# Hyena's transform on half odd frequencies: upper input frequencies folded from the lower ones by VectorE, the direct term's product on ScalarE

**Profiler page.** The page is one execution under the profiler, slowest core; times in us unless marked ns, Lnnn a source line. Parts: engine busy times, 40 slices in busy tenths (PEclk is TensorE's granted clock), DMA queues, the critical chain, the costliest instruction groups (busy, mean ns, idle before and its releaser), DMA issues.

```text
span 1801.1 us, 37283 instructions
## 1 busy us (share of the span) xinstructions
PE 1745.2 (97%) x13784; PEld 1649.4 (92%) x13784; DVE 1230.7 (68%) x2017; ACT 983.3 (55%) x1368; POOL 12.8 (1%) x20
## 2 busy tenths in 40 slices
PE   7999999999999999999999999999999999899997
PEld 7999999888999987569999999999999876799997
DVE  6887666587766587888666578766566665577654
ACT  4467744365775444216774446775444644467742
POOL 0000200000000000000000000000000000000000
PEclk9999999999999998999999999999999999999999
DMA  6567664433766454205666455657454431256661
GB/s 208 167 200 225 185 221 137 154 106 104 245 186 218 156 160 130 69 1 156 195 188 210 144 170 183 197 182 239 156 172 151 135 134 59 82 163 187 185 214 67
DMA packets 79545, 290.15 MB, mean 161 GB/s; under 512 B 9739, under 2 KB 12140, under 8 KB 79340
## 3 DMA queue, kind: packets, MB, share of 16 engines
q1 hardware_dynamic: 79468, 289.12, 51.0%
HBM read 288.03 MB, written 1.05 MB: 161 GB/s over the span
## 4 chain that ended last, share of the span: by engine, by line
PE 85%; DVE 9%; ACT 2%; issue 2%; DVEq 0%; DMA 0%; SPq 0%; ACTq 0%
PE bank L522 24%; PE bank L524 24%; PE bank L523 24%; DVE wlo L1489 2%; PE bank L813 2%; PE bank L754 1%; PE bank L800 1%; DVE conv_cv L1597 1%; DVE rinv L1495 1%; PE bank L909 1%; ACT whi L1102 1%; PE bank L1005 1%; PE bank L1015 1%; PE bank L978 1%; PE bank L743 0%
## 5 line engine op out<-in xcount | busy, mean ns | idle before, releaser
L522 PE MATMUL bank<-xh,whi 128*128 128x256 f32 (+1 forms) x2736 | 776.3, 284 | 8.0 <-DVE wlo L1489 7.7
L523 PE MATMUL bank<-xl,whi 128*128 128x256 f32 (+1 forms) x2736 | 771.3, 282 | 0.0
L524 PE MATMUL bank<-xh,wlo 128*128 128x256 f32 (+1 forms) x2736 | 770.7, 282 | 0.0
L1102 ACT CAST whi<-raw 128x1024 fp32r<-128x1024 f32 (+1 forms) x490 | 538.3, 1099 | 362.4 <-PE bank L524 323.5
L1489 DVE TENSOR_TENSOR wlo<-raw,whi 128x1024 fp32r<-128x1024 f32 (+1 forms) x491 | 629.8, 1283 | 4.8 <-ACT whi L1102 2.7
L522 PEld LDWEIGHTS bank<-xh,whi 128*128 128x128 f32 x2736 | 517.8, 189 | 25.8 <-DVE wlo L1489 14.4
L524 PEld LDWEIGHTS bank<-xh,wlo 128*128 128x128 f32 x2736 | 518.4, 189 | 0.0
L523 PEld LDWEIGHTS bank<-xl,whi 128*128 128x128 f32 x2736 | 515.1, 188 | 1.1 <-issue 1.0
L522 PE MATMUL bank<-ffn_hh,whi 128*128 128x256 f32 x880 | 246.7, 280 | 0.0
L524 PE MATMUL bank<-ffn_hh,wlo 128*128 128x256 f32 x880 | 246.7, 280 | 0.0
L523 PE MATMUL bank<-ffn_hl,whi 128*128 128x256 f32 x880 | 245.8, 279 | 0.0
(11 more groups left out here) (327 smaller groups left out, 2047.8 us busy)
## 6 DMA issues: line engine op xcount, KB each, us to landing
raw<-in_w SPq DMA_DIRECT2D x414, 512.0 KB, 3.6
raw<-in_w SPq DMA_DIRECT2D x80, 704.0 KB, 4.2
att_bias<-in_bias SPq DMA_DIRECT2D x4, 512.0 KB, 5.5
hy_w<-in_filt_w SPq DMA_DIRECT2D x8, 256.0 KB, 5.1
hy_decay<-in_decay SPq DMA_DIRECT2D x4, 512.0 KB, 4.4
mla_uq<-in_uq SPq DMA_DIRECT2D x1, 1152.0 KB, 5.0
x<-in_xT SPq DMA_DIRECT2D x1, 1024.0 KB, 5.9
out<-x SPq DMA_DIRECT2D x8, 128.0 KB, 2.0
```

What stands on the lines that cost most here:

```text
L522: pe.matmul(ps, whi[:, slot, wc], hi[:, k, cols], start=first, stop=False)
L523: pe.matmul(ps, whi[:, slot, wc], lo[:, k, cols], start=False, stop=False)
L524: mm = pe.matmul(ps, wlo[:, slot, wc], hi[:, k, cols], start=False, stop=last)
L1102: nc.scalar.copy(whi[:, p % RING, 0:k * P], raw[:, p % RING, 0:k * P]).then_inc(panel_hi, 1)
```

**Old kernel.**

| | before |
|---|---|
| median of 3 runs, us | 1801.72 (1796.35 to 1802.8) |
| profiled execution's own time, us | 1802.91 |
| its span, us | 1801.1 |
| PE busy, us (share) | 1745.2 (97%) |
| DVE busy, us (share) | 1230.7 (68%) |
| ACT busy, us (share) | 983.3 (55%) |
| mean granted TensorE clock | 0.989 |

**Computes.**

```python
def long_conv(u, n):
    uf = u.astype(jnp.float32)
    y = jnp.fft.irfft(jnp.fft.rfft(uf, n=2 * seq, axis=1) * h_freq[:, n], n=2 * seq, axis=1)[:, :seq]
    return (y + uf * f_skip[n].astype(jnp.float32)).astype(u.dtype)

z = x1 * long_conv(v, 0)
z = x2 * long_conv(z, 1)
return z @ w_out
```

**Patch.** The frequencies are shifted by a half, so that no frequency 0 and no middle one needs a row of its own: the one-row `middle` matmul, its copy, the `edges` copies and the memset in `multiply` go. The values are turned by even and odd steps, so that the tables of the filter (`hdft`) serve the input too. For the 128 lower frequencies the even and the odd steps' parts are still added up in PSUM (four matmuls). For the 128 upper ones TensorE makes only twice the odd steps' part (two matmuls in place of four), ScalarE copies it to SBUF (`odd_parts`), and VectorE subtracts it from the lower frequencies (two more operations in `multiply`, after the lower half's product). The product of the direct term moves from VectorE (line 1823) to ScalarE (`skip`), into four buffers instead of two. A table of 2 x 512 columns gives way to one of 256 columns.

```diff
-                            ("H", [P, 2, 5, HC], F32), ("frY", [P, 4, HC], F32),
-                            ("fdft", [P, 2, 2 * SEQ], F32), ("hdft", [P, 4 * P + 4], F32), ("idft", [P, 4, SEQ], F32),
+                            ("H", [P, 2, 4, HC], F32), ("frY", [P, 4, HC], F32), ("far", [P, 2, HC], F32),
+                            ("twice", [P, 2 * P], F32), ("hdft", [P, 4 * P], F32), ("idft", [P, 4, SEQ], F32),
...
+    skipped = [up[:, 0, 0:SEQ], up[:, 1, 0:SEQ], silu[:, 0, 0:SEQ], silu[:, 1, 0:SEQ]]
...
-                    if n >= 2:
-
-                        pe.wait_ge(hs["Y"], 2 * (n - 2) + r + 1)
+                    if n >= 2 and r == 0:
+
+                        pe.wait_ge(hs["folded"], n - 1)
...
-            def filter_spectra(n, which=range(5)):
+            def filter_spectra(n, which=range(4)):
 
                 for i in which:
-                    part, r = ((0, 0), (0, 1), (1, 0), (1, 1), (0, 0))[i]
-                    if i >= 3:
-                        pe.wait_ge(hs["even"], 2 * n + i - 2)
-                    rows = slice(0, P if i < 4 else 1)
-                    pe.matmul(spectrum_bank(n, i)[rows, :], hy["hdft"][:, i * P:i * P + rows.stop],
-                              filter_parts(n)[part][:, r, :], start=True, stop=True).then_inc(hs["Hps"], 1)
+                    if i == 3:
+                        pe.wait_ge(hs["even"], 2 * n + 1)
+                    pe.matmul(spectrum_bank(n, i)[:], hy["hdft"][:, i * P:(i + 1) * P],
+                              filter_parts(n)[i // 2][:, i % 2, :], start=True, stop=True).then_inc(hs["Hps"], 1)
 
             def turn(u):
 
-                pe.wait_ge(hs["middle"], max(u + 1, 2))
-                pe.wait_ge(hs["inv"], max(u + 1, 2))
                 if u == 0:
                     pe.wait_ge(hs["wings"], 2)
                 if u >= 2:
+                    pe.wait_ge(hs["even"], 2 * u + 2)
+                    pe.wait_ge(hs["inv"], u + 1)
                     pe.wait_ge(hs["z"], HJ * (u - 1))
                 for r in range(2):
                     for j in range(HJ):
                         mm = pe.transpose(turn_bank(u, r)[:, j * P:(j + 1) * P],
-                                          hy["z"][:, HJ * (u % 2) + j, r * P:(r + 1) * P], ident)
+                                          hy["z"][:, HJ * (u % 2) + j, r:SEQ:2], ident)
...
-                for i, f in enumerate((0, 2, 1, 3)):
+                for part in range(2):
                     for r in range(2):
-                        mm = pe.matmul(bank[4 + f][:], hy["fdft"][:, r, f * P:(f + 1) * P], turned_values(u)[:, r, :],
-                                       start=r == 0, stop=r == 1)
-                    if i % 2:
-                        mm.then_inc(hs["U"], 1)
+                        mm = pe.matmul(bank[4 + 2 * part][:], hy["hdft"][:, (2 * part + r) * P:(2 * part + r + 1) * P],
+                                       turned_values(u)[:, r, :], start=r == 0, stop=r == 1)
+                mm.then_inc(hs["U"], 1)
+                for part in range(2):
+                    mm = pe.matmul(bank[5 + 2 * part][:], hy["twice"][:, part * P:(part + 1) * P],
+                                   turned_values(u)[:, 1, :], start=True, stop=True)
+                mm.then_inc(hs["U"], 1)
...
-            def even_parts(n, with_middle=True):
+            def even_parts(n):
                 act.wait_ge(hs["norm"], n + 1)
                 for part in range(2):
-                    act.wait_ge(hs["Hps"], 5 * n + 2 * part + 1)
+                    act.wait_ge(hs["Hps"], 4 * n + 2 * part + 1)
                     nc.scalar.copy(hy["H"][:, n % 2, 2 * part + 1, :],
                                    spectrum_bank(n, 2 * part)[:]).then_inc(hs["even"], 1)
-                if with_middle:
-                    middle_part(n)
-
-            def middle_part(n):
-                act.wait_ge(hs["Hps"], 5 * n + 5)
-                nc.scalar.copy(middle, spectrum_bank(n, 4)[0:1, :]).then_inc(hs["middle"], 1)
-
-            def edges(n):
-
-                H = hy["H"][:, n % 2]
-                act.wait_ge(hs["wings"], n + 1)
-                act.wait_ge(hs["middle"], n + 1)
-                link(nc.scalar.copy(H[:, 4, :], H[:, 0, :]))
-                link(nc.scalar.copy(H[0:1, 4, :], H[0:1, 1, :]))
-                nc.scalar.copy(H[0:1, 1, :], middle).then_inc(hs["H"], 1)
 
             def turned(u):
                 act.wait_ge(hs["turned"], u + 1)
                 nc.scalar.copy(turned_values(u)[:, 0, :], turn_bank(u, 0)[:])
                 nc.scalar.copy(turned_values(u)[:, 1, :], turn_bank(u, 1)[:]).then_inc(hs["ut"], 1)
+
+            def skip(u):
+
+                act.wait_ge(hs["inv"], 1)
+                if u:
+                    act.wait_ge(hs["z"], HJ * u)
+                for j in range(HJ):
+                    cc = HJ * (u % 2) + j
+                    e = nc.scalar.activation(skipped[j], hy["z"][:, cc, :], ACT.Identity, bias=0.0,
+                                             scale=v("c_skip", u // 2 * C + cc))
+                e.then_inc(hs["skip"], 1)
+
+            def odd_parts(u):
+
+                act.wait_ge(hs["U"], 2 * u + 2)
+                if u:
+                    act.wait_ge(hs["Y"], 2 * u)
+                nc.scalar.copy(hy["far"][:, 0, :], bank[5][:])
+                nc.scalar.copy(hy["far"][:, 1, :], bank[7][:]).then_inc(hs["odd"], 1)
 
             tap = first_taps(PH["in2"], 0, 4)
             for p in range(4, 24):
...
                 if p in (5, 14):
                     magnitudes_of(p // 14)
                 elif p in (9, 17):
-                    even_parts(p // 17, False)
-                elif p in (10, 18):
-                    middle_part(p // 18)
-                elif p in (12, 20):
-                    edges(p // 20)
+                    even_parts(p // 17)
                 if p == 21:
                     turned(0)
+                elif p == 22:
+                    odd_parts(0)
+            skip(0)
             for u in range(3):
                 if u:
+                    odd_parts(u)
                     even_parts(u + 1)
                 turned(u + 1)
-                if u:
-                    edges(u + 1)
                 if u < 2:
                     magnitudes_of(u + 2)
+                skip(u + 1)
+            odd_parts(3)
...
-                dve.wait_ge(hs["H"], n + 1)
-                link(V.memset(H[0:1, 2, :], 0.0))
+                dve.wait_ge(hs["wings"], n + 1)
+                far = hy["far"]
                 for f in range(2):
-                    dve.wait_ge(hs["U"], 2 * n + f + 1)
-                    ur, us = bank[4 + f][:], bank[6 + f][:]
-                    hc, hsn, hx = H[:, f, :], H[:, 2 + f, :], H[:, 4 if f == 0 else 1, :]
+                    if f == 0:
+                        dve.wait_ge(hs["U"], 2 * n + 1)
+                        ur, us = bank[4][:], bank[6][:]
+                    else:
+                        dve.wait_ge(hs["odd"], n + 1)
+                        V.tensor_tensor(far[:, 0, :], bank[4][:], far[:, 0, :], ALU.subtract)
+                        V.tensor_tensor(far[:, 1, :], far[:, 1, :], bank[6][:], ALU.subtract).then_inc(hs["folded"], 1)
+                        dve.wait_ge(hs["folded"], n + 1)
+                        ur, us = far[:, 0, :], far[:, 1, :]
+                    hc, hsn = H[:, f, :], H[:, 2 + f, :]
                     V.tensor_tensor(Yv[:, f, :], ur, hc, ALU.mult)
                     link(V.tensor_tensor(hy["t1"][:], us, hsn, ALU.mult))
                     link(V.tensor_tensor(Yv[:, f, :], Yv[:, f, :], hy["t1"][:], ALU.subtract))
-                    V.tensor_tensor(Yv[:, 2 + f, :], us, hx, ALU.mult)
+                    V.tensor_tensor(Yv[:, 2 + f, :], us, hc, ALU.mult)
                     link(V.tensor_tensor(hy["t1"][:], ur, hsn, ALU.mult))
                     V.tensor_tensor(Yv[:, 2 + f, :], Yv[:, 2 + f, :], hy["t1"][:], ALU.add).then_inc(hs["Y"], 1)
...
-                    t = up[:, j % 2, 0:SEQ]
-                    z = hy["z"]
-                    link(V.tensor_scalar(t, z[:, cc, :], v("c_skip", order * C + cc), None, ALU.mult))
+                    t, z = skipped[j], hy["z"]
+                    dve.wait_ge(hs["skip"], n + 1)
...
-    order = np.concatenate([np.arange(P), [P], SEQ - np.arange(1, P)])
+    order = np.concatenate([np.arange(P), SEQ - 1 - np.arange(P)]) + 0.5
     steps = np.concatenate([np.arange(0, SEQ, 2), np.arange(1, SEQ, 2)])
     w = 2 * np.pi * np.outer(t, order) / NFFT
-    alt = np.where(np.arange(SEQ) % 2, -1.0, 1.0)
-    fcos, fsin = np.cos(w), np.sin(w)
     we, wo = w[0::2, 0:P], w[1::2, 0:P]
-    odd = np.sin(wo)
-    odd[:, 0] = np.sin(np.pi / 2 * t[1::2])
-    hdft = np.zeros((P, 4 * P + 4), f)
-    hdft[:, 0:4 * P] = np.concatenate([np.cos(we), np.cos(wo), np.sin(we), odd], 1)
-    hdft[:, 4 * P] = np.cos(np.pi / 2 * t[0::2])
-    fsin[:, 0] = alt
-    fdft = np.concatenate([fcos, fsin], 1).astype(f).reshape(2, P, -1).transpose(1, 0, 2)
```

(47 more changed lines are left out.)

**Predicted.** The prediction took TensorE as the whole program's limit, with VectorE nearly as full in Hyena; +3.7 us for the fold, less about 1.8, at most 1.0 and at most 1.1, made about -0.2: 1801.5 us, range 1797 to 1805.

**Outcome.** The edit hardly moved the run time (+0.46%).

| | before | after |
|---|---|---|
| median, us | 1800.68 (1796.35 to 1803.14, 6 runs) | 1809.09 (1806.09 to 1810.67, 6 runs) |
| ratio after / before, 95% interval | | 1.0046 (1.0036 to 1.0055) |
| profiled execution's own time, us | 1802.91 | 1806.09 |
| its span, us | 1801.1 | 1804.3 |
| PE busy, us (share) | 1745.2 (97%) | 1737.7 (96%) |

The kernel became slower by 8.4 us, 0.46%: outside the forecast range of 1797 to 1805 us, though still under the half per cent that bounded "the same". Each engine's busy time moved the way that the diff says (TensorE's by 7.5 us less, not by the about 11 us of work that it lost, as part of the rest ran slower); what moved the time is the clock at which TensorE ran.

A forecast was written before the change was run, and what follows sets the result against it.

The forecast's parts named there:

- TensorE and VectorE take turns in Hyena: In Hyena's four units the engines alternate; TensorE loses about 11 us of work, but little of it reaches the end.
- The price of the fold on the path to the transforms back: Hyena's units 0 to 3: VectorE's two extra operations cost +1.4, +0.1, +0.8 and +1.4 us, +3.7 us in all.
- The one-row matmuls of the first two filters (middle rows): Between weight panels, where TensorE is full: dropping the first filters' two middle rows gives about -1.8 us.
- ScalarE's edge copies of the filter: Unit 0 of Hyena: these copies no longer hold up the turned values, at most -1.0 us.
- VectorE's shorter last loop: End of Hyena: VectorE can split the output projection's next panel sooner, at most -1.1 us.
- The sum is about -0.2 us: the saved matmuls become waits.: Whole kernel: the fold's +3.7 us against gains of about 1.8, at most 1.0 and at most 1.1 us.
- The strongest case for a slower end: ScalarE's in-order queue delays the odd copies, VectorE idles 2 to 2.5 us more per unit: 1811 us; slower: chance 0.03.

**Why the prediction was wrong.**

Hyena runs in four units, 0 to 3. In each, TensorE turns and transforms the values, VectorE multiplies them (now with the fold, its two subtractions, in between), and TensorE transforms the product back with 32 matmuls; between these it makes the next unit's filter.

The main cause of the slower time is TensorE's clock. The change took about 2.7 us of matmuls from TensorE in a middle unit (two matmuls of the transform and a middle row) and put the fold on VectorE, 1.3 us in its chain; this became waits of TensorE of 1.1 + 1.2, 3.0 + 1.2 and 3.7 us ahead of the transforms back of units 1, 2 and 3. In these transforms the granted clock then was 0.81, 0.70 and 0.81 on average, and from their starts to the next work they took 8.62, 9.97 and 8.44 us in place of 6.90, 6.91 and 6.82: 6.4 us in all. When only that idle time was filled with matmuls whose results nobody reads, the clock was 1.00 in all three, they took 6.99, 6.98 and 6.83 us, and the time fell from 1809.09 to 1800.72 us.

Point by point:

- TensorE and VectorE take turns in Hyena, and most of the saved matmuls become waits: right. Unit 1's transform back began 22.98 us after unit 0's, against 23.00 before, although TensorE had 2.7 us less to do.
- The price of the fold on the path to the transforms back was forecast as +1.4, +0.1, +0.8 and +1.4 us in units 0 to 3. From the end of one transform back to the start of the next, units 2 and 3 took 15.95 and 13.26 us against 14.80 and 11.92, so +1.15 and +1.34, and unit 1 none; in unit 0 the changed kernel's lead (how much earlier its trace begins the same work) shrank by 1.36 us, from 3.65 to 2.29, over the product. Right in size.
- The one-row matmuls of the first two filters (middle rows), which lie between weight panels where TensorE is full, were to give 1.8 us. From the first filter's sums to unit 0's turn the changed kernel with filler took 55.41 us. The kernel before with two of the eight matmuls of each unit's transform left out, and the one with the direct term on ScalarE, which have these rows and ran the first filter's spectra at nearly the same pace (4.52 us for six records against 4.41), took 57.56 and 57.59: about 2.2 us. Right in size.
- ScalarE's edge copies of the filter, no longer ahead of unit 0's turned values, were to give at most 1.0 us: TensorE's wait for these values fell from 1.0 to 0.2 us. Right.
- VectorE's shorter last loop was to let the output projection's next panel be split up to 1.1 us sooner: wrong, and it could have been read. TensorE's wait there is 1.1 us before and after. VectorE's loop had ended, and VectorE stood idle 0.65 us before and 1.52 us after for TensorE's matmuls of the projection's first panels; the chain of waits goes from these (to 814.76 us) over VectorE's addition of their result (from 814.91) to the split (from 815.25), and after at 821.55, 821.70 and 822.04. So VectorE's loop wasn't what the split waited for.
- The step that failed outright: "The sum is about -0.2 us: the saved matmuls become waits." It took a wait of TensorE as costing only its own length and priced the work behind it as before. The runs show that the work behind the wait becomes longer too, and the trace of the kernel before had such a place: behind a wait of 3.21 us the granted clock was 0.50 from 736 to 738 us, and the eight small matmuls of a turn took 1.97 us, where the next two turns took 1.10 and 1.09. With the terms above, as measured, the sum is -2.2 - 0.8 + 1.4 + 1.15 + 1.34, about +0.9 us, and where the clock was held up by filler the kernel did measure within 0.1% of the kernel before. The clock's 6.4 us bring the sum to +7.3, beside +8.4 measured; the rest is left open.
- The strongest case for a slower end was put on ScalarE's in-order queue, at 1811 us: near in time, wrong in cause. The copies of the odd part end before VectorE wants them in all four units, by 1.38 to 1.41 us (751.88 us in unit 1, where the fold begins at 753.29), and the kernel before with the direct term's product moved to ScalarE alone measured 1800.74 us beside 1800.59 of the kernel before.

The rival reading, that the fold on VectorE's path is the whole loss, doesn't hold: with the fold in place and TensorE filled the loss was gone, and with no fold but a quarter of the transform's matmuls taken from TensorE the kernel took 1804.96 us, a ratio to the kernel before of 1.0025 (1.0011 to 1.0038). It holds in part: without the fold the change took 1800.89 us, 8.2 us less, of which the trace puts about 5 us on the chain of waits and 3 us in the clock. But the fold's time on the path, 3.9 us against the kernel before, was in the forecast and is nearly met by the gains of 2.2 and 0.8 us; the clock was not.

The Trainium skill's page "TensorE: Matmul & The Clock Gate", section "Part 1: The HAM clock gate (the "warmup" mystery)", says that the throttled state is the default and that activity releases it. By that rule idle time on TensorE makes the work behind it slow, and the trace agrees: the granted clock was 0.50 in the first 4 us behind the waits of 2.98 and 1.23 us, and 1.00 in the same transform back when filler stood ahead of it.

That the other executions of the changed kernel lost still more to the clock than the profiled one fits, but is not shown by a trace: the timed executions had mean granted clocks of 0.987 at 1806.09 us, 0.985 at 1808.28 to 1809.65 us and 0.984 at 1810.67 us.

**What to carry to other kernels.**

When a change takes work from TensorE in a stretch where another engine ends last, don't stop at "the gain becomes a wait": look at what stands behind the new wait, and at what the granted clock did behind waits of that kind in the same trace, and price that work at the lower level as well. In such a stretch a saving on TensorE pays only if the other engine's part is shortened too; here, a few matmuls nobody needs were worth 8.4 us. And for a wait that is to shrink, read in the chain what released it, not which loop ran beside it.

**What the runs showed that was not expected.**

The clock fell behind pairs of waits, with the turn's 1.1 to 1.2 us of small matmuls between them, of 1.09 and 1.23, 2.98 and 1.23, 1.67 and 1.58, and 0.71 and 1.36 us, and behind single waits of 3.72, 2.37 and 2.38 us; it stayed at 1.00 behind 0.53, 0.65, 1.04, and 0.41 and 1.23 us. And it made a program faster to give its busiest engine more to do: 1800.72 us with nine matmuls of 512 columns added, 1809.09 us without.
